# Moving the last norm chain and ple's folds, and halving the last columns, in an eight-core decoder layer

**Trace summary.** How to read it: one execution, slowest core, us unless ns; L and a number is a source line. 1 busy time by engine, 2 the same in 40 slices (tenths; PEclk the granted TensorE clock), 3 DMA queues, 4 the chain that set the end, 5 groups by cost and what they waited for, 6 DMA issues and landing times.

```text
span 410.7 us, 5582 instructions; the slowest of 8 cores (405.9 to 410.7 us)
## 1 busy us (share of the span) xinstructions
PE 371.4 (90%) x2296; PEld 218.2 (53%) x2296; DVE 100.3 (24%) x238; ACT 104.6 (25%) x222; POOL 21.3 (5%) x32
## 2 busy tenths in 40 slices
PE   3386999999999999999999999999999977677895
PEld 3055683756747464647747674767744423223532
DVE  3557210631441413130232122224000200000301
ACT  3732507052342314132133123323101100000200
POOL 0394100000000000000000000000000000000000
PEclk9888999999999999999999999999999999999789
DMA  7999999999999999999999999999999999999950
GB/s 193 326 339 328 339 334 334 349 337 332 344 327 337 330 339 334 336 339 339 338 335 337 330 337 344 338 330 343 335 338 335 334 345 335 335 345 342 326 197 34
DMA packets 19176, 132.12 MB, mean 322 GB/s; under 512 B 2128, under 2 KB 2640, under 8 KB 3664
## 3 DMA queue, kind: packets, MB, share of 16 engines
q1 hardware_dynamic: 19152, 131.76, 95.2%
HBM read 131.49 MB, written 0.26 MB: 321 GB/s over the span
## 4 chain that ended last, share of the span: by engine, by line
PE 74%; DMA 18%; DVE 4%; SPq 1%; ACT 1%; issue 1%; DVEq 0%
PE acc L816 36%; DMA w_st<-w_stream 18%; PE acc L820 9%; PE acc L822 8%; PE acc L821 8%; PE tp L888 6%; PE sc L910 1%; DVE w_lo L578 1%; PE sc L920 1%; PE yv L947 1%; PE tp L984 1%; PE tp L1021 1%; DVE causal L583 1%; PE yv L937 1%; ACT w_hi L448 1%
## 5 line engine op out<-in xcount | busy, mean ns | idle before, releaser
L816 PE MATMUL acc<-w_st,h_own 128*64 128x512 f32 x512 | 123.2, 614 | 6.9 <-DMA w_st<-w_stream 6.9
L816 PEld LDWEIGHTS acc<-w_st,h_own 128*64 128x64 f32 x512 | 33.9, 139 | 65.7 <-issue 62.0
L820 PE MATMUL acc<-hT,w_hi 128*128 128x256 f32 x160 | 46.4, 290 | 5.1 <-DVE w_lo L578 5.1
L578 DVE TENSOR_TENSOR w_lo<-w_st,w_hi 128x512 fp32r<-128x512 f32 x72 | 45.6, 694 | 8.0 <-ACT w_hi L448 7.8
L821 PE MATMUL acc<-hT,w_hi 128*128 128x256 f32 x160 | 45.4, 284 | 0.0
L822 PE MATMUL acc<-hT,w_lo 128*128 128x256 f32 x160 | 45.4, 284 | 0.0
L816 PE MATMUL acc<-w_st,gates 128*64 128x512 f32 x128 | 31.0, 601 | 13.5 <-DMA w_st<-w_stream 13.4
L888 PEld LDWEIGHTS tp<-fold,chunk 128*128 128x128 f32 x256 | 30.9, 191 | 20.3 <-issue 19.4
L448 ACT ACTIVATE w_hi<-w_st 128x512 fp32r<-128x512 f32 x72 | 39.3, 621 | 9.2 <-DMA w_st<-w_stream 9.2
L820 PEld LDWEIGHTS acc<-hT,w_hi 128*128 128x128 f32 x160 | 30.8, 193 | 12.0 <-issue 12.0
L820 PE MATMUL acc<-w_hi,hT 128*128 128x256 f32 x128 | 36.8, 287 | 0.0
(11 more groups left out here) (142 smaller groups left out, 243.6 us busy)
## 6 DMA issues: line engine op xcount, KB each, us to landing
w_st<-w_stream SPq DMA_DIRECT2D x121, 1024.0 KB, 19.5
w_st<-w_stream SPq DMA_DIRECT2D x4, 512.0 KB, 18.0
xr<-x_rest SPq DMA_DIRECT2D x2, 768.0 KB, 12.1
own_sb<-x_own SPq DMA_DIRECT2D x1, 538.5 KB, 4.5
small_sb<-small SPq DMA_DIRECT2D x1, 256.0 KB, 13.6
out_y<-gated SPq DMA_DIRECT2D x2, 128.0 KB, 2.1
values_mem<-w_f SPq DMA_DIRECT2D x1, 64.0 KB, 13.1
p_sb<-p_own SPq DMA_DIRECT2D x1, 64.0 KB, 14.6
```

The costliest lines, as they stand in the source:

```text
L578: dve.tensor_tensor(w_lo[:, u % RING, piece(i)], w_st[:, u % RING, piece(i)], w_hi[:, h % PARTS, piece(i)].bitcast(F32), ALU.subtract).the ...
L816: return pe.matmul(out_[rows, :], lhs, w_st[:, u % RING, cols], start=first, stop=last)
L820: pe.matmul(out_, lhs[0], rhs[0], start=start, stop=False)
```

**Starting point.**

- runs, us: 410.07, 408.73, 410.96; median 410.07
- profiled execution, us: 412.48, of which the slowest core's span is 410.7
- spans of cores 0 to 7, us: 405.9, 408.4, 408.3, 408.1, 409.2, 407.3, 409.2, 410.7
- busy on core 7: TensorE 90%, its weight loads 53%, ScalarE 25%, VectorE 24%, GpSimd 5%
- weight stream: 131.76 MB in 95.2% of the queue's time

**Reference program.**

```python
merged = sigmoid(g_a) * y_a + sigmoid(g_b) * y_b
out = merged @ w_out                       # 2048 x 2048
x = x + rms_norm(out, post_norm_g)
e = p @ w_ple                              # ple: 256 x 2048
gate = sigmoid(x @ w_ple_gate)             # 2048 x 2048
x = x + gate * e
```

**Patch.**

1. Out 3's fold, gain, sums, mean, scale and new sums are placed right behind its own last unit. The spread into `yv` is no task of its own any more: it is issued inside the ple unit, between its two banks.
2. The folds of ple are placed two units later, behind the second unit of gate 0. Its evacuation stays where it was.
3. Gate 1 is accumulated in two banks of 256 columns each (`LAST_PARTS`, `LN` = 256). Units 0 to 2 issue, for each k, a matmul for either part. The last unit's weights are laid out part by part and loaded in three pieces (half, quarter, quarter); it finishes part 0 over all four k first, then part 1. A task `last` for each part takes the place of evacuate, fold and result: 256-column evacuation, two tiles of fold, tanh, two VectorE steps, and a store of its own (64 KB for 128 KB).

```diff
@@ -61,6 +61,9 @@
          62: ("va", 2, 0), 67: ("va", 2, 1), 72: ("ka", 6, 0), 75: ("ka", 7, 0), 80: ("va", 3, 0), 82: ("va", 3, 1)}
+LAST_PARTS, LN = 2, N // 2
+LT = LN // P
+LAST_PIECES = (0, UNIT // 2, 3 * UNIT // 4, UNIT)
 LAST_OUT, LAST_GATE = ("out", D_MODEL // N - 1), ("gate", D_HALF // N - 1)
@@ -78,7 +81,7 @@
     BANK[_c] = _bank
-    _bank += BANKS_OF.get(_c[0], 1)
+    _bank += LAST_PARTS if _c == LAST_GATE else BANKS_OF.get(_c[0], 1)
 U_END = len(UNITS)
@@ -98,24 +101,25 @@
 for (_what, _n), _u in sorted(LAST.items(), key=lambda item: item[1]):
-    if _what == "out":
-        _last = _n == D_MODEL // N - 1
+    if (_what, _n) == LAST_OUT:
+        for _task in ("evacuate", "fold", "out_gain", "out_sums"):
+            _place(_u, _task, (_what, _n))
+        _place(_u, "out_mean", 0)
+        _place(_u, "out_scale", 0)
+        for _i in range(D_MODEL // N):
+            _place(_u, "new_sum", _i)
+    elif _what == "out":
         _place(_u, "evacuate", (_what, _n))
...
         _place(_u + 1, "out_gain", (_what, _n))
-        _place(_u + (1 if _last else 2), "out_sums", (_what, _n))
-        if _last:
-            _place(_u + 1, "out_mean", 0)
+        _place(_u + 2, "out_sums", (_what, _n))
     elif _what == "ple":
...
         for _i in range(GATES):
-            _place(_u, "fold", ("e", _i))
-        _place(_u, "out_scale", 0)
-        for _i in range(D_MODEL // N):
-            _place(_u, "new_sum", _i)
+            _place(_u + 2, "fold", ("e", _i))
     elif (_what, _n) == LAST_GATE:
-        for _task in ("evacuate", "fold", "result"):
-            _place(_u, _task, (_what, _n))
+        for _i in range(LAST_PARTS):
+            _place(_u, "last", _i)
     elif _what in FOLDED:
@@ -317,8 +323,8 @@
-            if u in (0, U_END - 1):
-                eng.wait_ge((last_loaded if u else first_loaded)[half], 16)
+            if u == 0:
+                eng.wait_ge(first_loaded[half], 16)
             else:
@@ -341,6 +347,8 @@
             return acc[(BANK[what, n] + i) % 4]
+
+        last_chunk = chunk[:, len(FOLDS) % FOLD_RING, :]
@@ -371,13 +379,16 @@
-            for i in range(2):
-                c = slice(i * UNIT // 2, (i + 1) * UNIT // 2)
-                sp.dma_start(w_st[:, (U_END - 1) % RING, c], w_stream[U_END - 1, :, c]).then_inc(last_loaded[i], 16)
-            for n in range(GATES):
+            for i, (c0, c1) in enumerate(zip(LAST_PIECES, LAST_PIECES[1:])):
+                sp.dma_start(w_st[:, (U_END - 1) % RING, c0:c1], w_stream[U_END - 1, :, c0:c1]).then_inc(last_loaded[i], 16)
+            for n in range(GATES - 1):
                 sp.wait_ge(result_ready, n + 1)
                 sp.dma_start(out[:, n, :], gated[:, n, :]).then_inc(stored, 16)
-            sp.wait_ge(stored, 16 * GATES)
+            for i in range(LAST_PARTS):
+                c = slice(i * LT * OWN, (i + 1) * LT * OWN)
+                sp.wait_ge(part_ready, i + 1)
+                sp.dma_start(out[:, GATES - 1, c], gated[:, GATES - 1, c]).then_inc(stored, 16)
+            sp.wait_ge(stored, 16 * (GATES - 1 + LAST_PARTS))
@@ -506,9 +517,26 @@
+            def last_evacuate(i):
+                if i == 0:
+                    f = len(FOLDS)
+                    act.wait_ge(t_done, T_INDEX[FOLDS[f - FOLD_RING]] + 1)
+                act.wait_ge(part_done, i + 1)
+                act.activation(last_chunk[:, i * LN:(i + 1) * LN], bank(*LAST_GATE, i)[:, 0:LN], ACT.Copy).then_inc(part_out, 1)
+
+            def last_gate(i):
+                act.wait_ge(t_done, T_INDEX["last", i] + 1)
+                c = slice(i * LT * OWN, (i + 1) * LT * OWN)
+                act.activation(gated[:, GATES - 1, c], t_bank(("last", i))[:, 0:LT * OWN], ACT.Tanh, scale=0.5).then_inc(part_tanh, 1)
+
             def task(what, n):
...
                     evacuate(*n)
+                elif what == "last":
+                    last_evacuate(n)
+                    if n:
+                        for i in range(LAST_PARTS):
+                            last_gate(i)
                 elif what == "fold":
@@ -765,6 +793,15 @@
                     dve.tensor_tensor(x_new[:, k, :], x_new[:, k, :], x_sb[:, k, :], ALU.add).then_inc(xn_ready, 1)
+                elif what == "last":
+                    k = slice((GATES - 1) * CT + n * LT, (GATES - 1) * CT + (n + 1) * LT)
+                    v = tiled(gated[:, GATES - 1, n * LT * OWN:(n + 1) * LT * OWN])
+                    if n == 0:
+                        t_read(dve, ("e", GATES - 1))
+                    dve.wait_ge(part_tanh, n + 1)
+                    dve.scalar_tensor_tensor(out=v, in0=v, scalar=1.0, in1=eT[:, k, :], op0=ALU.add, op1=ALU.mult).then_inc(part_step, 1)
+                    dve.wait_ge(part_step, n + 1)
+                    dve.tensor_tensor(v, v, x_new[:, k, :], ALU.add).then_inc(part_ready, 1)
                 elif what == "result":
@@ -836,7 +873,7 @@
                 if j == 0:
-                    take_bank(what, n, BANKS_OF.get(what, 1))
+                    take_bank(what, n, LAST_PARTS if (what, n) == LAST_GATE else BANKS_OF.get(what, 1))
                 if what in FOLDED:
@@ -850,6 +887,27 @@
                         lhs, k0 = yT, SWA_PAIRS if what == "ya" else 0
+                    if u == U_END - 1:
+                        pe.wait_ge(last_loaded[0], 16)
+                        for q in range(LAST_PARTS):
+                            for i in range(UK):
+                                if q and i % 2 == 0:
+                                    pe.wait_ge(last_loaded[1 + i // 2], 16)
+                                k = UK * j + i
+                                at_ = (q * UK + i) * LN
+                                r_ = halves(bank(what, n, q)[:, 0:LN], lhs[:, k, :], u, slice(at_, at_ + LN), i, False,
+                                            k >= UK * units - 2)
+                            r_.then_inc(part_done, 1)
+                        return
+                    if (what, n) == LAST_GATE:
+                        unit_loaded(pe, u, 0)
+                        for i in range(UK):
+                            k = UK * j + i
+                            for q in range(LAST_PARTS):
+                                r_ = halves(bank(what, n, q)[:, 0:LN], lhs[:, k, :], u, slice(i * N + q * LN, i * N + (q + 1) * LN), i,
+                                            k < 2, False)
+                        r_.then_inc(unit_done, 1)
+                        return
                     for i in range(UK):
@@ -880,6 +938,9 @@
                                         True, True)
+                        if c == 0:
+                            pe.wait_ge(diagonal_ready, 2)
+                            spread(yv[:, 0:OWN], diagonal[0:OWN, :]).then_inc(out_spread, 1)
                 r_.then_inc(unit_done, 1)
@@ -956,6 +1017,17 @@
                     turn_chunk(t_bank(n), chunk[:, f % FOLD_RING, :]).then_inc(t_done, 1)
+                elif what == "last":
+                    if n:
+                        pe.wait_ge(gate_tanh, GATES - 1)
+                    else:
+                        t_free(pe, (what, n))
+                    pe.wait_ge(part_out, n + 1)
+                    for i in range(LT):
+                        at_ = n * LN + i * P
+                        r_ = pe.matmul(t_bank((what, n))[:, i * OWN:(i + 1) * OWN], last_chunk[:, at_:at_ + P], fold[:, :],
+                                       start=True, stop=True)
+                    r_.then_inc(t_done, 1)
                 elif what == "rest_sums":
@@ -1009,9 +1081,6 @@
                     sums(sc[0:OWN, 0:1], out_sq, range(n[1] * CT, (n[1] + 1) * CT)).then_inc(sums_done, 1)
-                elif what == "out_scale":
-                    pe.wait_ge(diagonal_ready, 2)
-                    spread(yv[:, 0:OWN], diagonal[0:OWN, :]).then_inc(out_spread, 1)
                 elif what == "scores":
```

More of the change, by code:

```diff
@@ L161 @@
             T_USES.append(_n)
-        elif _task in ("rest_sums", "rest_spread", "turn_v", "f_gates", "f_turn", "rotate_q", "rotate_k", "double_k", "probs_t"):
+        elif _task in ("last", "rest_sums", "rest_spread", "turn_v", "f_gates", "f_turn", "rotate_q", "rotate_k", "double_k", "probs_t"):
             T_USES.append((_task, _n))
@@ L285, in build @@
         w_loaded = [sem(f"w_loaded{i}") for i in range(RING)]
-        last_loaded = [sem(f"last_loaded{i}") for i in range(2)]
+        last_loaded = [sem(f"last_loaded{i}") for i in range(len(LAST_PIECES) - 1)]
         hi_ready, lo_ready, unit_done = sem("hi_ready"), sem("lo_ready"), sem("unit_done")
@@ L312, in build @@
         xn_step, xn_ready = sem("xn_step"), sem("xn_ready")
+        part_done, part_out = sem("part_done"), sem("part_out")
+        part_tanh, part_step, part_ready = sem("part_tanh"), sem("part_step"), sem("part_ready")
         gate_tanh, gate_step, result_ready, stored = sem("gate_tanh"), sem("gate_step"), sem("result_ready"), sem("stored")
@@ L1064, in stream @@
         elif what == "gate":
```

(6 more changed lines are left out.)

**After the run.** The edit hardly moved the run time (-0.34%).

The changed kernel took 408.86 us (median of 22 runs, 407.54 to 410.36), the kernel before, beside it, 410.23. The ratio is 0.9966, with a 95% interval of 0.9954 to 0.9978: 1.4 us less, 0.9 to 1.9. In some executions the cores of a die show a lower granted clock and take some per cent longer (one execution of f1: 0.87 to 0.93 and spans of 423 to 428 us on cores 4 to 7, 0.98 to 0.99 and 402 to 404 us on the others); times and ratios here leave these out. The forecast of 1.8 less (408.3, ratio 0.9957) lies within it; "same" within 0.5% was the likeliest outcome and is what came.

What follows compares the result with a forecast made beforehand. It took the weight stream, then TensorE from 379.91 us, to bound core 7, with little slack behind TensorE. Matmuls' end -0.6 and tail -1.2 made -1.8 us: 410.07 to 408.3, range 406.3 to 410.3.

Steps and rivals of the forecast that it cites:

- What bounds it: Last 60 us of core 7: weight stream until 379.91 us, then TensorE, behind the landings by only about 1 us.
- Norm chain: Out's last unit to gate 0: reordering starts gate 0 at about 384.5, 3.2 us sooner; diagonal wait about 0.1.
- Folds at no cost: ple's folds, 2.0 us, moved behind gate 0's second unit: cost nothing while TensorE waits for weights there anyway.
- The sum: Whole kernel: -0.6 us at the matmuls' end and -1.2 in the tail, -1.8 us together.
- End of the matmuls: Gate 1's last matmul ends at 404.65 to 404.75 instead of 405.31: 0.6 us sooner, set by its third unit's landing.
- Halves: Gate 1's units issue 16 records of 256 columns instead of 8; the sum takes 1.75 us a unit.
- B: Rival, slower: longer units in gate 1; its full loss sets the range's top, 410.3; chance 0.15, half partial.
- the list of what would prove the forecast wrong: Gate 1: units of 2.5 us, granted clock 0.5 after 396, start before 395 without a wait, or last landings moved.
- Tail: Last matmul to end: smaller evacuation, folds, tanh and VectorE steps; 4.2 us, 1.2 less, 0.9 at upper-bound prices.
- A: Rival: last landings come sooner, so the head start of 3.2 us carries through to the end; 405.7 us, chance 0.12.
- C: Rival, slower: TensorE's wait before gate 1 brings a fall of the granted clock within it; 411.2 us, chance 0.10.
- D: Rival, no effect: smaller pieces of the last load land later by about the gain; 409.8 us, chance 0.10.

Runs made afterwards that it cites:

- f1: Changed kernel with the load of gate 1's third unit split into two halves, a semaphore each; 405.1 us twice, one run of the kernel before 407.2; ratio untested.
- e4: Kernel before with the loads of gate 0's four units cut to 64 KB each; 413.4 and 417.0 us, kernel before beside it 414.3.
- e3: Changed kernel with ple's folds put back right behind the ple unit, ahead of gate 0; ratio to the kernel before 0.9983 (0.9962 to 1.0003).
- e5: Changed kernel with the loads of gate 0's four units cut to 64 KB each; two executions took 409.2 and 410.0 us.
- e2: Norm chain and ple's folds in the new places, gate 1 and tail as in the kernel before; ratio to it 0.9985 (0.9963 to 1.0007).
- e1: New gate 1 halves and tail only, norm chain and ple's folds placed as in the kernel before; ratio to it 0.9966 (0.9938 to 0.9995).
- e6: Changed kernel with both even k issued before both odd k in units 0 to 2 of gate 1; profile only, no ratio.
- f3: Changed kernel unaltered, timed again as a reference; 412.6 and 413.7 us, its ratio of 0.9565 says nothing of the change.

**Why the prediction was right.**

**What bounds it.** Right: before, TensorE's chain was the later one on four of eight cores (T 4.3 to 4.8 us after the third landing), and the landings bound the other four (3.79); now the landings bind on all eight. From ple's landing to the end took a mean of 30.7 us before and 30.2 in e4, so there was little to gain from the stream alone.

**Norm chain.** Predicted 3.2 us sooner. Where the clock held, gate 0 starts 4.3 to 4.7 us after ple's landing instead of 7.5: 2.8 to 3.2. On the four cores where it fell the start is at 5.0 to 6.0. The wait for the diagonal, put at 0.1, is 0.23.

**Folds at no cost.** Right at full clock under the cover of the landings, by e3's seven cores. In e5, without the cover, they cost their 1.9 us.

**Clock.** The sum has no term for the granted clock. All eight cores had a fall to half between 382 and 393 us before, for 3.4 to 6.9 us; four have one of 3.4 us now, between 374 and 382, and one of e2's eight. The landings hid most of that gain; what they didn't hide is the next item. That the fall went with the old order shows in other profiles too: all 24 cores of before, e1 and e4 have one there, 8 of 32 of changed, e2, e3 and e5. e3 has the folds in their old place and a fall on two cores, so it is not the folds by themselves. Why the new order has fewer stays open.

**End of the matmuls.** This is the term that was mis-sized: -0.6 forecast. Over the cores the distance from the third landing to T fell from a mean of 4.17 to 4.00, 0.2 us, which with the tail's 1.2 makes the 1.4 that was measured; e2 by itself gives 0.6 with an interval of -1.5 to +0.3. The step took the slowest core of one execution, 0.5 us above 3.79, for the rule, while four of eight cores stood at 3.79 and had nothing to gain. Who was late goes with the clock. On cores 1, 4, 5 and 7 of before the granted clock stood at half for 6.8 to 6.9 us, on cores 0, 2, 3 and 6 for 3.4, and the first four are the late ones; in e1 the five with 6.8 are the late five. Stretches of core 4 (T 4.84) and core 0 (T 3.79) of before:

```profile
384.30:391.00 6.70, 5.68 (x16) 2.26 (x17) 3.12 (x8) 0.38 (x1) 0.00 (x0) 0.50 0.98 336
...
382.40:385.60 3.20, 3.20 (x8) 1.05 (x9) 2.04 (x6) 0.00 (x0) 0.00 (x0) 0.50 1.01 348
```

By this the head start gave in the end what the longer fall had cost, and no more. The step also said that the last landing doesn't bind, which was wrong on cores 1 and 3. There the last landing came 3.6 to 3.8 us after the third one instead of 2.5, and T is 0.8 after it:

```profile
397.56 1.97 PE L853 MATMUL acc<-w_st,x_new 128*64 128x256 f32 x16 [1.16 <-DMA w_st<-w_stream]
400.09 1.95 PE L853 MATMUL acc<-w_st,x_new 128*64 128x256 f32 x16 [0.56 <-DMA w_st<-w_stream]
```

(Core 1 of the changed kernel: the last unit waits too.) The third piece of the load by itself doesn't do it: e1, e3 and e6, with the same three pieces, have 2.5 to 2.7. The store of gate 0's result is under way at the same time (5.8 us from issue to landing on core 1, 3.2 on core 6, where the last two landings are 2.5 apart); whether it delays the last load was not tested, and the cause stays open.

**Halves.** No run of before shows the 1.75 us that the sum takes for a unit of 256-column matmuls, and none shows the loss behind B's chance, the upper end of the range and the 2.5 us a unit in the list of what would prove the forecast wrong. What the runs show: 5.45 us for three units (e1), at most 0.05 a unit more than the 5.30 of before, 3.69 for two, and 1.97 for a unit by itself on all eight cores of the changed kernel, against 1.90 to 1.94 of before. With four calls on one half first (e6) a unit by itself took 2.81 to 2.83, so the order of the calls does count.

**Tail.** -1.2 forecast, 5.38 to 4.15 measured. Each price held: evacuation 0.38, tanh 0.28 for 0.27, VectorE steps 0.29 for 0.28.

**Rivals.** A (the head start carries through) is out by the interval and by the waits. With shorter loads (e5) 4.1 of its 4.4 us came, but not by its mechanism alone: it left out the folds, which are then paid, and the fall of the clock, which then didn't come. B, longer units, didn't come: 1.97 by itself, 5.45 for three. C, a fall of the clock within gate 1, didn't come on any of the eight cores, nor on any core above 0.95 of mean clock in the other profiles. In f3 it did on two cores whose mean granted clock was 0.91 and 0.92. Core 4 waited 2.23 us before the third unit, and the clock then stood at half:

```profile
418.09 5.37 PE L853 MATMUL acc<-w_st,x_new 128*64 128x256 f32 x32 [2.23 <-DMA w_st<-w_stream]
...
418.20:421.50 3.30, 3.30 (x17) 2.30 (x19) 0.00 (x0) 0.00 (x0) 0.00 (x0) 0.50 0.16 58
```

Two units took 5.37 there instead of 3.69, and T came 5.5 us after the third landing. Whether 0.10 was a fair chance for it, one such profile doesn't tell. D, later landings from smaller pieces, isn't seen in e1, e3 and e6, while cores 1 and 3 of the changed kernel leave it open. Its price was also added up wrong: a last landing at 405 with 0.7 behind it ends the matmuls 0.4 later than before, which with the tail's -1.2 makes -0.8, not -0.3.

**What to carry to other kernels.**

The chain that ended last doesn't say how much slack stands behind the engine that it names. Before a head start is credited, read the landing of each remaining load and count how far behind it the consumer really is; everything beyond that is hidden. Work moved under that cover is hidden too, not gone: it is paid again when the cover goes (1.9 us of folds in e5). Work after the last landing has no such cover: the steps shortened there show in full in the spans (5.38 us to 4.15), and a load split so that its consumer can begin sooner moved the end of the matmuls by more (0.4 us in the spans) than three microseconds of work moved ahead of it (0.2).

**What was not expected of the hardware.**

The same sixteen records of 256 columns took 1.97 us with two calls at a time on one column half, and 2.81 to 2.83 with four (e6): eight pairs of starts in steps of 0.216 us, against four single starts, four pairs and four single ones. And the granted clock stood at half for the 13 us from 383 to 396 on one core (e3, core 6) while TensorE was busy for 12.26 of them.
